# Attention of a two-layer hybrid block: thirds of probabilities times values one unit earlier, modulation steps between scores and transposes

### What is the reference?

```python
def attend(q_nope, q_rope, k_nope, k_rope, v):
    s = jnp.einsum('bqhd,bkhd->bhqk', q_nope, k_nope, preferred_element_type=jnp.float32)
    s = s + jnp.einsum('bqhr,bkr->bhqk', q_rope, k_rope, preferred_element_type=jnp.float32)
    p = jax.nn.softmax(s * ATTN_SCALE, axis=-1).astype(v.dtype)
    return jnp.einsum('bhqk,bkhd->bqhd', p, v)
...
for l in range(DEPTH):
    ada_lat = silu_c @ ada_w[l] + ada_b[l]
    ada_ctx = silu_cc @ ada_w[l] + ada_b[l]
    ...
    # latent queries see context and latent keys; context queries see context keys only,
    # and are computed in the first layer alone
```

### What does the change do?

Each third of `mix` stands one unit earlier: behind the scores at units 4, 5, 6 and 8, 9, 10, where it was at 5, 6, 7 and 9, 10, 11. In the first layer the modulation steps move by twos from behind the transposes of units 3, 5, 7 and 9 to between the scores and the transposes of units 1, 2, 3 and 7. Nothing is computed that was not computed before, and the three buffers of modulation weights stay.

```diff
+ADA_UNITS = (1, 2, 3, 7)
...
                 for u, (j, b) in enumerate(units):
                     if u + 2 < len(units):
                         scores(u + 2)
-                    if u >= 5 and (u - 5) % 4 < 3:
-                        mix((u - 5) // 4, (u - 5) % 4)
+                    if u >= 4 and u % 4 < 3:
+                        mix(u // 4 - 1, u % 4)
+                    if l == 0 and u in ADA_UNITS:
+                        if u == ADA_UNITS[0]:
+                            pe.wait_ge(v_act.sem, v_act.at((l, h2)))
+                        for s in range(2):
+                            pe_ada(pe, 8 * modulation + 2 * ADA_UNITS.index(u) + s)
...
                         ins = pe.transpose(ps[:, 2, c * P:c * P + P], pr[:, u % 3, c * P:c * P + P], ident[:, :])
                     ins.then_inc(pt_done.sem, pt_done.mark((l, h2, u)))
-                    if l == 0 and 2 <= u < 10:
-                        if u == 2:
-                            pe.wait_ge(v_act.sem, v_act.at((l, h2)))
-                        if u % 2:
-                            for s in (u - 3, u - 2):
-                                pe_ada(pe, 8 * modulation + s)
```

### What does the profiler show before the change?

How to read it: one execution, slowest core, us unless ns; L and a number is a source line. 1 busy time by engine, 2 the same in 40 slices (tenths; PEclk the granted TensorE clock), 3 DMA queues, 4 the chain that set the end, 5 groups by cost and what they waited for, 6 DMA issues and landing times.

```text
span 2169.4 us, 30634 instructions
## 1 busy us (share of the span) xinstructions
PE 2128.9 (98%) x12532; PEld 1900.0 (88%) x12532; DVE 1227.0 (57%) x1858; ACT 506.4 (23%) x818; POOL 903.5 (42%) x492
## 2 busy tenths in 40 slices
PE   6999999999999999999999999999999999999998
PEld 4999999877799999999999998888777787888886
DVE  6998991455663546454565424594266757263353
ACT  3115121354400220111201111322255213010010
POOL 2432443200243354444444442445411365766662
PEclk9999999999999999999999999999999999999998
DMA  7263354233453332122223254536310552322221
GB/s 282 96 141 104 115 182 150 93 119 120 189 199 129 144 122 88 60 77 88 78 88 103 95 202 187 116 136 214 119 50 23 194 179 94 107 96 97 97 97 68
DMA packets 105390, 267.80 MB, mean 123 GB/s; under 512 B 22650, under 2 KB 42490, under 8 KB 103470
## 3 DMA queue, kind: packets, MB, share of 16 engines
q1 hardware_dynamic: 68928, 190.87, 25.7%
q10 hardware_dynamic: 36334, 75.07, 10.6%
HBM read 227.56 MB, written 37.88 MB: 122 GB/s over the span
## 4 chain that ended last, share of the span: by engine, by line
PE 90%; DVE 7%; ACT 1%; DMA 1%; issue 1%; SPq 0%; DVEq 0%; ACTq 0%
PE ps L484 68%; PE ps L1067 3%; PE ps L605 2%; PE ps L941 2%; PE ps L1081 2%; PE ps L493 2%; PE ps L1117 2%; DVE t_out L2251 2%; DVE t_in L2251 1%; PE ps L800 1%; PE ps L499 1%; PE ps L967 1%; PE ps L979 1%; PE ps L1014 1%; PE ps L930 1%; DMA ada_first<-in_ada_w 1%
## 5 line engine op out<-in xcount | busy, mean ns | idle before, releaser
L1315 POOL TENSOR_SCALAR whi<-raw 128x1024 fp32r<-128x1024 f32 x244 | 274.0, 1123 | 1213.2 <-PE ps L484 664.3
L1318 POOL TENSOR_TENSOR wlo<-raw,whi 128x1024 fp32r<-128x1024 f32 x244 | 630.0, 2582 | 20.4
L484 PE MATMUL ps<-hh,whi 128*128 128x384 f32 (+1 forms) x1560 | 462.9, 353 | 0.3 <-DVE ada L631 0.3
L484 PE MATMUL ps<-hh,wlo 128*128 128x384 f32 (+1 forms) x1560 | 459.9, 351 | 0.0
L484 PE MATMUL ps<-hl,whi 128*128 128x384 f32 (+1 forms) x1560 | 459.8, 351 | 0.0
L484 PEld LDWEIGHTS ps<-hh,whi 128*128 128x128 f32 x1560 | 283.7, 188 | 21.0 <-ACT mr L1753 1.0
L484 PEld LDWEIGHTS ps<-hl,whi 128*128 128x128 f32 x1560 | 285.1, 188 | 18.6 <-issue 0.2
L484 PEld LDWEIGHTS ps<-hh,wlo 128*128 128x128 f32 x1560 | 285.1, 188 | 18.4
L2184 DVE SCALAR_TENSOR_TENSOR x<-ps,ada,x 128x384 f32<-128x384 f32 (+1 forms) x160 | 80.5, 546 | 331.3 <-PE ps L484 331.3
L484 PE MATMUL ps<-midh,whi 128*128 128x384 f32 (+1 forms) x768 | 231.2, 355 | 1.8 <-DVE midl L2214 1.8
L484 PE MATMUL ps<-midh,wlo 128*128 128x384 f32 (+1 forms) x768 | 229.7, 353 | 0.0
(11 more groups left out here) (260 smaller groups left out, 2961.9 us busy)
## 6 DMA issues: line engine op xcount, KB each, us to landing
raw<-in_w_main SPq DMA_DIRECT2D x244, 512.0 KB, 3.3
ada_gap<-in_ada_w SPq DMA_DIRECT2D x40, 512.0 KB, 9.6
ada_mixer<-in_ada_w SPq DMA_DIRECT2D x32, 512.0 KB, 4.0
g_d<-gt ACTq DMA_DIRECT2D x24, 384.0 KB, 2.4
gl<-g_d ACTq DMA_DIRECT2D x8, 1152.0 KB, 6.8
ada_first<-in_ada_w SPq DMA_DIRECT2D x16, 512.0 KB, 15.3
cout_d<-cz SPq DMA_DIRECT2D x12, 512.0 KB, 5.0
cout<-cout_d ACTq DMA_DIRECT2D x6, 1024.0 KB, 9.5
```

Source lines behind the costliest of these rows:

```text
L484: ins = pe.matmul(bank(p, h, a, b), ww[:, w % W_SLOTS, kw * P:(kw + 1) * P], xx[:, kx, a:b], start=(first and i == 0 and j == 0), stop=(la ...
L1315: pool.tensor_scalar(whi[:, u, :], raw[:, u % 2, :], 1.0, 0.0, ALU.mult, ALU.add).then_inc(w_split.sem, 1)
L1318: pool.tensor_tensor(wlo[:, u, :], raw[:, u % 2, :], whi[:, u, :].bitcast(F32), ALU.subtract).then_inc(w_split.sem, 1)
```

### How fast was the old version?

| | before |
| --- | --- |
| time, median of 3 (lowest to highest) | 2168.96 us (2167.75 to 2169.91) |
| profiled execution: its own time | 2171.22 us |
| profiled execution: span | 2169.4 us |
| TensorE busy | 2128.9 us (98%) |
| VectorE busy | 1227.0 us (57%) |
| ScalarE busy | 506.4 us (23%) |
| share of TensorE in the chain that ended last | 90% |
| of that chain: scores (L1067), modulation steps (L605), `mix` (L1081), transposes (L1117) | 3%, 2%, 2%, 2% |

### What happened to the run time?

About level: a run takes 0.32% more time than it did.

| | before | after |
| --- | --- | --- |
| time, median (lowest to highest), 11 runs each | 2169.55 us (2165.89 to 2171.14) | 2176.52 us (2170.95 to 2177.70) |
| ratio, 95% interval | | 1.0032 (1.0024 to 1.0040) |
| profiled execution: its own time | 2171.22 us | 2173.96 us |
| profiled execution: span | 2169.4 us | 2172.2 us |

A forecast was written before the change was run, and what follows sets the result against it. TensorE was taken to bound the attention, its work unchanged, so only gaps between its instructions count. Gains of about 6 us against losses of about 9.7 us gave 3.7 us more: 2172.7 us, range 2166.5 to 2178.

The forecast's parts named there:

- faster case: Whole kernel: weights land near 3.1 us and unit 8 waits vanish; 6 us gain against 3, some 2165 us.
- The weights: Attention, layer one: each pair's fourth modulation step waits for the first one's buffer; 4.4 us lost in all.
- `mix` at unit 8: Waits for the copy of unit 7's transposes; 0.75 us a pair, 3 us lost.
- The last units: Last unit of a last pair has nothing before its transposes; loses 0.7 us in layer one, 1.1 us in layer two.
- Unit 4 of the second pair: Waits for a late copy; 0.5 us lost.
- The gains: Steps cover early units' waiting, 1.6 us second pair, 1.4 us other three; with cheaper changeovers, weight waits, layer two, about 6 us.
- The 1.2 us of waiting for weights: Time that modulation steps waited for weights in the kernel before; it goes, winning 1.2 us.
- Layer two: The attention of the second layer wins about 0.5 us, beside the loss in its last unit.
- a block of steps behind transposes: Changing to a step from transposes costs about 0.1 us more than from scores; 1.6 us won over 16 places.

### Why the prediction had the side and the range, and what it mis-sized

The main cause. The change made the kernel slower because two pieces of TensorE's work were put where what they need is not there yet, and because the early units had little idle time to give. The time rose from 2169.55 to 2176.52 us; the intervals between transposes, which hold all of the work in question, rose by 5.2 us, and the runs take that apart, in one order of undoing:

- +3.5 us: waits for modulation weights. Steps in three units running ask for six weights through three buffers. With loads cut from 512 KB to 64 KB (the kernel then leaves most of the weights unloaded and computes wrong modulation values, with the same instructions at the same places), the intervals fell from 175.73 to 172.27 us, and the kernel took 2169.48 us, 1.0003 of the one before.
- +3.75 us: the place of the thirds and of the last two steps. With short loads, the thirds back at their old units and the last two steps one unit later, the intervals fell from 172.27 to 168.52 us and the time to 2165.19 us, 0.9986 of the one before.
- -2.0 us: what is left, the gain that the early units really bring (170.51 to 168.52 us). With both undone, the three early intervals are longer than in the kernel before by 10.5 us, the three that the steps left (3 to 4, 5 to 6, 9 to 10) shorter by 13.4 us, and the others longer by 0.9 us.

The parts depend on the order. With the thirds alone moved, and no matmul waiting for weights, the intervals already grew by 5.0 us (2172.92 us, 4.8 us more than the kernel before beside it); with the steps alone moved they grew by 6.2 us (2175.57 us).

The prediction was 2172.7 us within 2166.5 to 2178: losses of 9.7 us against gains of 6 us (its items add up to 6.3, and its faster case, 3 us below the kernel before, is 2166 and not 2165 us). It gave slower by over 0.2% a chance of 0.40, and a little more, 0.45, to a time within 0.2%. Its side was right and the range held; the size was 3.7 us against 7.0 measured (5.2 in the traces). Its steps:

- The weights. It took 4.4 us for the fourth step's wait for the buffer of the first. With the short loads all intervals lost 3.5 us and the early ones 3.8 us. Right in cause and nearly in size. The single waits differ: the block of steps at unit 2 ends 0.6 to 0.7 us late in three pairs and 1.5 us in one.
- `mix` at unit 8. It took 3 us for the copy of unit 7's transposes (1.71 us from the start of the transposes to the end of the copy). The wait is there in every pair, 0.54 us each, 2.1 us together; the interval 7 to 8 grew by 2.06 us. Right in cause, 0.9 us too large: the transposes and short scores that cover the copy were counted at 0.98 us, and `mix` could have started 1.23 us behind the start of the transposes.
- The last units. It took 0.7 us in layer one and 1.1 us in layer two for a last unit with nothing in front of its transposes. In layer one the last pair got back only 0.39 us (1.38 to 0.99) where the others got back 1.20 to 1.23: 0.8 us. In layer two the last pair grew by 1.0 us. Right in both. The timeline of layer two's last pair in the changed kernel shows the empty place:

```profile
1696.68 1.08 PE L1082 MATMUL ps<-pt,vv 128*64 128x256 f32 x8
1696.79 0.80 ACT L1714 COPY pt<-ps 128x768 f32<-128x768 f32 x1 [1.17 <-PE ps L1123]
1697.73 0.85 PE L1123 MATMUL ps<-early,pr 128*128 128x128 f32 x6
1698.61 0.80 ACT L1714 COPY pt<-ps 128x768 f32<-128x768 f32 x1
1698.71 0.62 DVE L2119 TENSOR_SCALAR pr<-pr,rsm 128x768 f32<-128x768 f32 x1
1699.56 0.85 PE L1123 MATMUL ps<-early,pr 128*128 128x128 f32 x6 [0.98 <-ACT pt L1714]
```

  The next transposes start at 1699.56 after 0.98 us of waiting for that copy: 1.83 us after 1697.73, though no work lies between. VectorE's normalised probabilities, which they read, were ready only 0.08 us before the copy ended (1699.33 against 1699.41), so a faster copy alone would gain little. In the kernel before, a third of `mix` stood there, and that interval took 1.83 us as well. The third had been free where it was, and at unit 4 it costs 1.09 us (1.97 to 3.06).
- Unit 4 of the second pair was to wait 0.5 us. It did not: 2.93 us before, 2.87 us after.
- The gains. About 6 us were counted, and this is where the prediction failed. It counted the early units' slack at 1.6 us in the second pair and 1.4 us in the other three together, from a pace of 2.3 us and an estimate of 1.75 us of work for a unit's transposes and scores. Filled with twelve pairs of steps (12.1 us at 1.01 us each) and with no wait for weights (the run with the short loads), the early intervals grew by 10.6 us (24.50 to 35.08), so only 1.5 us of the work was hidden, half of the 3.0 us counted. A bare interval in the other pairs takes 1.86 to 2.04 us, and a filled one 2.85; less 1.01 us of steps that leaves 1.84 us of work, not 1.75. Part of the slack was also out of reach. The first interval of each pair hid only 0.1 us of the steps over the four pairs (8.35 to 12.30 us with 4.04 us put in), the other two 1.4 us. Behind unit 0 the wait stands in front of the scores, whose weight load waits for ScalarE's exponential, and the steps come after them; that interval stays at 3.12 to 3.16 us in three pairs, with short loads too. The changed kernel's third pair:

```profile
513.11 0.30 PEld L1068 LDWEIGHTS ps<-kkh,qqh 128*128 128x128 f32 x2 [0.32 <-ACT pr L1690]
```

- The 1.2 us of waiting for weights that the change was to take away was hardly time. It lay on TensorE's queue of weight loads, which runs beside the matmuls. The tile's view of the kernel before says who waited:

```profile
who waited for it (us, times):
  PEld ps L605: 1.2, 4
```

  No matmul is in the list. The interval 9 to 10, where it stood, was longer than with the thirds moved alone, where no such wait is left, by 0.24 us over all four pairs.
- Layer two was to win 0.5 us beside the loss in its last unit. It won nothing: its four pairs changed by +0.11, +0.05, +0.27 and +1.02 us.
- That a block of steps behind transposes costs about 0.1 us more than one behind scores held. For 1.01 us of work, taking the steps out gave 1.20 us at the interval 5 to 6 (13.49 to 8.69 over four) and, with the steps alone moved, 1.06 us at 9 to 10 (13.24 to 9.02), of which 0.06 us is the wait for weights that stood there.

The losses counted came to 9.7 us and the gains to 6. By undoing them, the losses were 7.2 us (3.5 and 3.75) and the gains 2.0 us, which gives 5.2 us. Both sides were counted too large, the gains by more, and that the difference came out 1.5 us from the traces' is in part luck: the errors cancel.

That the granted clock made the difference is not borne out. Its mean in the profiled executions is 0.993 before and 0.995 after, and in the attention both run at full clock. What the 1.8 us between the intervals' 5.2 us and the medians' 7.0 us are is open; the interval of the ratio, 5.2 to 8.7 us, just holds both numbers.

### What carries over to other kernels?

Before work is moved into an idle place, ask for each place how long it would be if it were empty. Here a unit has a floor of 1.83 us, from transposes over the copy of their one PSUM tile to the next transposes, and 1.01 us of work in such an interval without scores is free (1.83 us with a third of `mix` in it and without), while it costs about 0.9 us beside full scores (10.6 us for twelve pieces). And work that reads what a copy or a load brings should stand behind work that doesn't: with the modulation steps in front of the first transposes that wait for the long copy, 2.15 us were enough where `mix` in the same place took 2.78 us. Work that streams its weights and is bunched needs its buffers back in time: here six loads were wanted within three units through three buffers that each took a median of 4.2 us from issue to landing. That more buffers would have removed the wait as the shorter loads did was not tried.

### What did the runs show of the hardware?

- A load's landing time falls by much less than its size here: an eighth of the bytes (64 KB for 512 KB) landed in 2.2 us in place of 4.2 us (medians), and the shortest were 1.9 and 3.2 us. The Trainium skill's page "DMA: Bandwidth & Descriptors", section "Anatomy of one DMA — SWDGE (gpsimd) path", gives a fixed cost of about 2.0 us and the bytes at 436 GB/s on top, for DMAs that GpSimd issues; an estimate by that page is 2.2 us and 3.2 us. These loads are issued by SyncE, for which the section states no such figure. Their shortest landings are near that estimate (0.3 us below it for 64 KB), the median of the 512 KB loads is 1.0 us above it.
- A wait that the profile lists on TensorE's weight loads (PEld) need not delay a matmul: four such waits, 1.2 us in all before the change, stood against 0.24 us in the intervals. By their length, those of 0.23 and 0.24 us cost nothing to speak of, and those of 0.36 and 0.40 us cost 0.10 and 0.13 us, against the kernel with the thirds alone moved. In the changed kernel one of 0.21 us behind unit 2 cost nothing (2.84 us for the interval), and two of 0.43 us 0.15 us each (3.00 and 3.01 us). One of these:

```profile
478.83 0.16 PEld L606 LDWEIGHTS ps<-ada_mixer,svec 128*32 128x32 f32 x8 [0.43 <-DMA ada_mixer<-in_ada_w]
```
